# The order of TensorE's small matmuls in a chunked recurrence

## Chip, cores and metric

The kernel runs on the eight cores of one Trainium2 chip. Each core does one prompt sequence of the batch and 16 of the 128 sampled sequences, with all weights, and the cores do not talk to each other. The metric is the device time of the slowest core, in microseconds.

## The reference

One inference step of a two-layer decoder, for a prompt of 8 x 2048 tokens and 128 x 8 sampled tokens, width 1024. Each layer norms its input, multiplies it by `w_in`, and shares the result out to four mixers: a short gated convolution (A), pooling over windows (B), a gated linear recurrence with four heads of 64 (C, HGRN2), and a convolution of width 31 (D). Their outputs, joined, are multiplied by `w_out`, normed and added to the input; then comes a SwiGLU feed-forward. Mixer C is the one that the change touches:

```
q = silu(zq); f = lb + (1-lb) * sigmoid(zf); k = 1 - f; v = zi
S_t = diag(f_t) S_{t-1} + k_t v_t^T;   o_t = S_t^T q_t
# in chunks, with b the running sum of log f inside a chunk:
attn = sum_k q exp(b_t - b_s) k            for s <= t     (scores)
o    = attn v  +  (q exp(b)) S             (value part, state part)
S'   = exp(b_end) S + (k exp(b_end - b))^T v              (state update)
y_c  = headRMSNorm(o) * silu(g)
```

## The kernel before, in words

A core has 2048 prompt tokens and 16 sampled sequences of 8 tokens. They are cut into four tiles of 544 columns: 256 prompt tokens, 32 sampled ones, 256 prompt tokens. The four tiles go through layer 1 and then layer 2, so there are eight groups g = 0 to 7. Activations lie with features on the partitions, weights come in 128 x 1024 units through nine slots of WR, issued by GpSimd.

Every engine has a program of its own, written from lists of steps (`mixer_steps`, `ffn_steps`, `tail_steps`). `schedule(engine)` puts the mixer steps of group i between the feed-forward steps of group i - 1, by the counts in `PLACES`, written out by hand for each engine. Group 0 has no feed-forward beside its mixers, and the last feed-forward has no mixers. Each engine runs its list in order. A `Tally` is a semaphore with the count at which a named event (`then_inc`) is done; `wait_ge` puts a wait into an engine's queue, and leaves it out where that engine has already waited for as high a count of the same semaphore. TensorE, ScalarE and VectorE have one semaphore each (`pe_done`, `act_done`, `dve_done`).

PSUM is two halves of four banks: `pf` for the feed-forward, `pm` for the mixers. `Banks.take` (from line 134) hands out banks of a half to a named group and makes TensorE wait for whoever last reads them.

The recurrence works on a tile in five chunks: 0 to 3 are 128 prompt tokens each, 4 is the 32 sampled tokens. Heads come as two pairs p = 0, 1, of two heads h = 0, 1, which lie on partitions 0 to 63 and 64 to 127. For each chunk there are two steps, each with a part on TensorE (lines 641 and 665), ScalarE (875, 881) and VectorE (1185, 1216):

- `ca(g, ch)`. TensorE transposes K of the chunk into bank 3 (2 matmuls), which ScalarE copies to KTOK. Then it computes scores of K (KT) against Q (QT), both parts of the tile MR, into banks 0 and 1, one for each h. A causal chunk of 128 is done as 64 x 64 (first half of the queries) and 64 x 128 (second half), for each p and h: 8 matmuls. VectorE masks them into AT (`at`).
- `cb(g, ch)`. TensorE computes the output O in bank 3: for each p, two value matmuls V x AT (h = 0, 1: 64 columns of the array each) and one state matmul SBD x QT, 128 x 128, where SBD holds the state of both heads of the pair as a block diagonal. Then the state update U in bank 2: four matmuls KTOK x V, 64 columns each. ScalarE copies O out. VectorE adds U to the state SS, scales it, writes SBD for the next chunk (`sbd`) and scales SS again. Chunk 4 has four sampled sequences: value matmuls ATS x V with 32 rows, eight state matmuls of 8 columns on S0BD, four update matmuls of 256 columns on VBLK.

In `mixer_steps` they stand in this order, with other steps between, and feed-forward steps where `PLACES` puts them: `cv(0), ca(0), ca(1), cv(1), cb(0), ca(2), cb(1), ln1, ca(3), cb(2), ca(4), cb(3), cb(4), hn`. `cv(c)` is the wide convolution (UDX x DWX, bank 2 + c), `ln1` the sums of a layer norm (SQM x ONEB, all four banks), `hn` the head norm (MR x IDOB), which waits for ScalarE's squares of the finished O.

All matmuls go through the helper `matmul`, line 95, and all transposes through line 98; the profile gives those lines, so its rows are to be told apart by their tiles.

Of the kernel before, what the change touches and what calls it, by code (L numbers as in the profile page):

```python
# [319 lines left out]
def build_program():  # L320
# [35 lines left out]
    with ExitStack() as es:  # L356
        def sb(name, shape, dt):
            return es.enter_context(nc.sbuf_tensor(name, shape, dt))
# [34 lines left out]
        KTOK = sb("KTOK", [128, 3, 256], BF16)  # L393
# [3 lines left out]
        SBD = sb("SBD", [128, 2, 128], BF16)  # L397
        S0BD = sb("S0BD", [128, 4, 2, 128], BF16)
        VBLK = sb("VBLK", [32, 2, 2, 4, 64], BF16)
# [9 lines left out]
        def carve(buf, off, shape, dt):  # L409
            n = 1  # L410
            for s_ in shape:
                n *= s_
            n32 = (n * (4 if dt == F32 else 2) + 3) // 4
            assert off % 4 == 0 and off // 4 + n32 <= 8 * W, (off, shape)
            ap = buf[:, off // 4: off // 4 + n32]
            if dt == BF16:
                ap = ap.bitcast(BF16)[:, 0:n]
            if len(shape) == 2:
                ap = ap.rearrange("p (a b) -> p a b", a=shape[0])
            elif len(shape) == 3:  # L420
                ap = ap.rearrange("p (a b c) -> p a b c", a=shape[0], b=shape[1])
            return ap, off + 4 * n32
# [17 lines left out]
        QT, off = carve(MR, 0, [2, W], BF16)  # L440
        KT, off = carve(MR, off, [2, W], BF16)
        O, off = carve(MR, off, [2, W], F32)
# [26 lines left out]
        pe_done, act_done, dve_done = Tally("pe_done"), Tally("act_done"), Tally("dve_done")  # L469
# [15 lines left out]
        mbank, fbank = Banks(PM), Banks(PF)  # L485
# [66 lines left out]
        def tensor(pe):  # L552
# [88 lines left out]
            def ca(g, ch):  # L641
                e = ch % 2
                lo, n = (CHUNK[ch], 128) if ch < 4 else (256, 32)
                f = mbank.take(pe, ("TK", g, ch), 3, 1, act_done, ("ktok", g, ch)).bitcast(BF16)
                pe.wait_ge(id_in, "id")
                for p in range(2):
                    pe.wait_ge(dve_done, ("KT", g, p))
                    t = pe.transpose(f[0:n, p * 128:(p + 1) * 128], KT[:, p, lo:lo + n], IDB)
                t.then_inc(pe_done, ("TK", g, ch))
                f = [mbank.take(pe, ("S", g, ch, h), h, 1, dve_done, ("at", g, ch, h)) for h in range(2)]  # L650
                rows = [slice(h * 64, (h + 1) * 64) for h in range(2)]
                for p in range(2):
                    pe.wait_ge(dve_done, ("QT", g, p))
                    if ch < 4:
                        for h, r in enumerate(rows):
                            pe.matmul(f[h][0:64, p * 128:p * 128 + 64], KT[r, p, lo:lo + 64], QT[r, p, lo:lo + 64], True, True)
                        mm = [pe.matmul(f[h][:, p * 128 + 64:p * 128 + 128], KT[r, p, lo:lo + 128], QT[r, p, lo + 64:lo + 128], True, True)
                              for h, r in enumerate(rows)]
                    else:
                        mm = [pe.matmul(f[h][0:32, p * 128:p * 128 + 32], KT[r, p, lo:lo + 32], QT[r, p, lo:lo + 32], True, True)  # L660
                              for h, r in enumerate(rows)]
                for h in range(2):
                    mm[h].then_inc(pe_done, ("S", g, ch, h))

            def cb(g, ch):
                e = ch % 2
                lo, n = (CHUNK[ch], 128) if ch < 4 else (256, 32)
                f = mbank.take(pe, ("O", g, ch), 3, 1, act_done, ("o", g, ch))
                pe.wait_ge(act_done, ("v", g, ch // 2))
                for p in range(2):  # L670
                    for h in range(2):
                        pe.wait_ge(dve_done, ("at", g, ch, 1))
                        at = AT[:, e, p * 2 + h, :] if ch < 4 else ATS[:, p * 2 + h, :]
                        pe.matmul(f[h * 64:(h + 1) * 64, p * 128:p * 128 + n], V[0:n, ch, p * 128 + h * 64:p * 128 + h * 64 + 64],
                                  at, True, False)
                    if ch < 4:
                        pe.wait_ge(dve_done, ("sbd", g, ch))
                        mm = pe.matmul(f[:, p * 128:(p + 1) * 128], SBD[:, p, :], QT[:, p, lo:lo + 128], False, True)
                    else:
                        pe.wait_ge(dve_done, ("s0bd", g))  # L680
                        for j in range(4):
                            mm = pe.matmul(f[:, p * 128 + 8 * j:p * 128 + 8 * j + 8], S0BD[:, j, p, :],
                                           QT[:, p, lo + 8 * j:lo + 8 * j + 8], False, j == 3)
                mm.then_inc(pe_done, ("O", g, ch))
                pe.wait_ge(act_done, ("ktok", g, ch))
                if ch < 4:
                    f = mbank.take(pe, ("U", g, ch), 2, 1, dve_done, ("ss", g, ch))
                    for p in range(2):
                        for h in range(2):
                            mm = pe.matmul(f[h * 64:(h + 1) * 64, p * 64:(p + 1) * 64],  # L690
                                           KTOK[:, e, p * 128 + h * 64:p * 128 + h * 64 + 64],
                                           V[:, ch, p * 128 + h * 64:p * 128 + h * 64 + 64], True, True)
                    mm.then_inc(pe_done, ("U", g, ch))
                    return
                for p in range(2):
                    f = mbank.take(pe, ("Us", g, p), (2, 0)[p], 1, dve_done, ("st", g, p))
                    pe.wait_ge(dve_done, ("vblk", g, p))
                    for h in range(2):
                        mm = pe.matmul(f[h * 64:(h + 1) * 64, 0:256], KTOK[0:32, 2, p * 128 + h * 64:p * 128 + h * 64 + 64],
                                       VBLK[:, p, h].rearrange("p a b -> p (a b)"), True, True)  # L700
                    mm.then_inc(pe_done, ("Us", g, p))

            def hn(g):
                for p in range(2):
# [240 lines left out]
        def vector(dve):  # L945
# [270 lines left out]
            def cb(g, ch):  # L1216
                if ch == 4:
                    for p in range(2):
                        st = STT[:, g % 2, :, p, :]
                        dve.wait_ge(pe_done, ("Us", g, p))  # L1220
                        dve.wait_ge(dve_done, ("s0bd", g))
                        dve.tt(st, mbank.of(("Us", g, p))[:, 0:256].rearrange("p (a b) -> p a b", a=4), st, ALU.add).then_inc(
                            dve_done, ("st", g, p))
                        dve.wait_ge(dve_done, ("st", g, p))
                        dve.tt(st, st, EBS[:, p, :].unsqueeze(2).broadcast_to([128, 4, 64]), ALU.mult).then_inc(
                            dve_done, ("stf", g, p))
                    return
                dve.wait_ge(pe_done, ("U", g, ch))
                dve.wait_ge(dve_done, ("s0", g) if ch == 0 else ("sn", g, ch - 1))
                dve.tt(SS[:], mbank.of(("U", g, ch))[:, 0:128].rearrange("p (a b) -> p a b", a=2), SS[:], ALU.add).then_inc(  # L1230
                    dve_done, ("ss", g, ch))
                dve.wait_ge(dve_done, ("ss", g, ch))
                dve.tt(SS[:], SS[:], E2[:, :, ch:ch + 1].broadcast_to([128, 2, 64]), ALU.mult).then_inc(dve_done, ("se", g, ch))
                if ch == 3:
                    return
                dve.wait_ge(dve_done, ("se", g, ch))
                for h_ in range(2):
                    r = slice(h_ * 64, (h_ + 1) * 64)
                    dve.tt(SBD[r, :, r], SS[r, :, :], E1[r, :, ch + 1:ch + 2].broadcast_to([64, 2, 64]), ALU.mult).then_inc(dve_done)
                dve_done.mark(("sbd", g, ch + 1))  # L1240
                dve.wait_ge(dve_done, ("sbd", g, ch + 1))
                dve.tt(SS[:], SS[:], E1[:, :, ch + 1:ch + 2].broadcast_to([128, 2, 64]), ALU.mult).then_inc(dve_done, ("sn", g, ch))
# [293 lines left out]
```

## Time and profile before

| | |
|---|---|
| device time, median of 3 runs | 1704.07 us (1703.01 to 1704.48) |
| profiled execution, span of its slowest core (5) | 1706.2 us |
| spans of the eight cores in that execution | 1696.5 to 1706.2 us |
| TensorE matmuls busy | 1605.0 us, 94% of the span |
| VectorE, ScalarE, GpSimd busy | 840.1, 745.1, 516.4 us |
| mean granted TensorE clock, core 5 | 0.979 |

The profile has no second time for its execution beside the span of each core, from the first to the last instruction. It is of one execution, and the numbers below are from core 5. A row of the timeline merges instructions of one kind that follow each other: its start, its length from the first start to the last end, and their number. Matmuls overlap in the array, so the starts are what tells how long TensorE was held. Where two shapes alternate, as the score matmuls do, the merged row names only the first.

### The profile page before, as it was taken

The numbers are of one execution on the slowest core, as the hardware profiler recorded it, in microseconds if no ns is written. First come the engines' busy times: TensorE is split into PE (matmuls) and PEld (weight loads), VectorE is DVE, ScalarE is ACT, GpSimd is POOL, SyncE is SP. The second block draws the span as 40 slices with busy tenths as digits, with TensorE's granted clock in tenths as the row PEclk, the third lists the DMA queues.
The fourth block names the chain that finished last, engine by engine and source line by source line (L and its number), as shares of the span: only waits on it lengthen the run. The fifth ranks groups of instructions, "written<-read, shape, count | busy, mean of one in ns | idle before, by whom it ended". The sixth has DMA issues, their size and how long they took to land.

```text
span 1706.2 us, 37916 instructions; the slowest of 8 cores (1696.5 to 1706.2 us)
## 1 busy us (share of the span) xinstructions
PE 1605.0 (94%) x14064; PEld 1293.4 (76%) x14064; DVE 840.1 (49%) x1790; ACT 745.1 (44%) x1173; POOL 516.4 (30%) x966
## 2 busy tenths in 40 slices
PE   5656999999999999999999999999999999999995
PEld 3434877888878887888778888788877888788884
DVE  5635654435643565355653656534654455535312
ACT  2545356333555325543345335554255533464111
POOL 2401433323234332323423243122233422222220
PEclk9957999999999999999999999999999999999998
DMA  9933998986669968648957698577597974535542
GB/s 219 243 71 105 199 195 177 157 206 208 169 139 196 272 173 207 152 147 240 235 155 170 197 226 199 103 134 225 160 193 175 209 250 141 149 114 166 173 132 95
DMA packets 127059, 301.69 MB, mean 177 GB/s; under 512 B 23424, under 2 KB 36864, under 8 KB 126592
## 3 DMA queue, kind: packets, MB, share of 16 engines
q0 software_dynamic: 90688, 246.67, 60.1%
q1 hardware_dynamic: 36192, 52.60, 9.9%
q8 instruction: 116, 1.90, 0.4%
q14 instruction: 63, 0.52, 0.1%
HBM read 289.30 MB, written 70.97 MB: 211 GB/s over the span
## 4 chain that ended last, share of the span: by engine, by line
PE 82%; ACT 5%; DMA 4%; DVE 4%; issue 2%; SPq 2%; POOL 0%; DVEq 0%; ACTq 0%; POOLq 0%
PE pf L95 52%; PE pm L95 29%; ACT L101 3%; DMA WR<-w_in_u 3%; SPq L131 2%; DVE NTMP L112 1%; ACT RSTM L101 1%; DMA UDX<-FFR 1%; ACT TMPF L101 1%; DVE FFR L104 1%; DMA WR<-w_down_u 1%; DMA XB<-xT 0%; DVE XB L104 0%; ACT FFR L101 0%; DVE HF L112 0%
## 5 line engine op out<-in xcount | busy, mean ns | idle before, releaser
L95 PE MATMUL pf<-HF,WR 128*128 128x272 bf16 x5632 | 675.8, 279 | 7.4 <-ACT TMPF L101 6.7
L95 PEld LDWEIGHTS pf<-HF,WR 128*128 128x128 bf16 x5632 | 546.4, 98 | 118.2 <-issue 16.9
L131 POOL DMA_DIRECT2D WR<-wb x530 | 284.7, 539 | 749.5 <-PE pf L95 483.3
L95 PE MATMUL pf<-ACTB,WR 128*128 128x272 bf16 x2816 | 333.3, 279 | 0.2 <-DMA WR<-w_down_u 0.2
L95 PEld LDWEIGHTS pf<-ACTB,WR 128*128 128x128 bf16 x2816 | 274.4, 98 | 52.3 <-issue 1.9
L95 PE MATMUL pm<-H,WR 128*128 128x272 bf16 x2240 | 272.4, 280 | 18.2 <-DMA WR<-w_in_u 5.0
L104 DVE TENSOR_TENSOR ACTB<-pf,TMPF 128x544 bf16<-128x544 f32 x176 | 127.4, 724 | 295.7 <-PE pf L95 216.6
L95 PEld LDWEIGHTS pm<-H,WR 128*128 128x128 bf16 x2240 | 216.5, 98 | 70.2 <-issue 30.9
L101 ACT ACTIVATE TMPF<-pf 128x544 f32<-128x544 f32 x176 | 109.7, 623 | 308.6 <-PE pf L95 277.2
L101 ACT ACT_TABLE_LOAD x116 | 148.8, 1283 | 72.8 <-PE pm L95 41.3
L101 ACT ACTIVATE MR<-pm 128x544 f32<-128x544 f32 (+4 forms) x184 | 94.7, 524 | 184.9 <-PE pm L95 184.6
L95 PE MATMUL pm<-MIX,WR 128*128 128x272 bf16 x1024 | 122.9, 282 | 2.5 <-ACT MR L101 1.8
L131 POOL DMA_DIRECT2D wb<-WR x174 | 96.1, 552 | 87.7 <-DMA WR<-w_in_u 39.5
L95 PEld LDWEIGHTS pm<-MIX,WR 128*128 128x128 bf16 x1024 | 100.6, 99 | 23.8 <-issue 4.4
L112 DVE SCALAR_TENSOR_TENSOR NTMP<-MR,PAR,RSTM 128x544 f32<-128x544 f32 x64 | 49.9, 779 | 139.4 <-ACT RSTM L101 139.4
L101 ACT ACTIVATE FFR<-pf 128x544 f32<-128x544 f32 x64 | 39.8, 622 | 135.6 <-PE pf L95 135.6
L101 ACT ACTIVATE SQM<-XB 128x544 bf16<-128x544 f32 x128 | 79.8, 652 | 33.5 <-DVE XB L104 24.5
L131 POOL DMA_DIRECT2D WR<-w_down_u x96 | 51.0, 534 | 135.3 <-PE pf L95 80.2
L95 PE MATMUL pm<-SQM,ONEB 128*128 128x272 bf16 x448 | 66.2, 296 | 27.1 <-ACT SQM L101 26.1
L95 PEld LDWEIGHTS pm<-SQM,ONEB 128*128 128x128 bf16 x448 | 42.7, 99 | 44.9 <-issue 37.4
L112 DVE SCALAR_TENSOR_TENSOR NTMP<-FFR,PAR,RSTF 128x544 f32<-128x544 f32 x64 | 49.8, 778 | 49.3 <-ACT RSTF L101 49.3
L112 DVE SCALAR_TENSOR_TENSOR HF<-XB,PAR,RSTM 128x544 bf16<-128x544 f32 x64 | 45.2, 779 | 51.6 <-ACT RSTM L101 51.6
(124 smaller groups left out, 1312.9 us busy)
## 6 DMA issues: line engine op xcount, KB each, us to landing
WR<-wb POOLq DMA_DIRECT2D x498, 256.0 KB, 3.8
wb<-WR POOLq DMA_DIRECT2D x158, 256.0 KB, 7.3
WR<-w_down_u POOLq DMA_DIRECT2D x64, 256.0 KB, 5.9
WR<-w_gate_u POOLq DMA_DIRECT2D x43, 256.0 KB, 6.4
WR<-w_up_u POOLq DMA_DIRECT2D x43, 256.0 KB, 6.7
WR<-w_in_u POOLq DMA_DIRECT2D x40, 256.0 KB, 9.7
XB<-xT SPq DMA_DIRECT2D x32, 272.0 KB, 9.8
x<-FFR SPq DMA_DIRECT2D x32, 272.0 KB, 10.3
```

Source lines behind the costliest of these rows:

```text
L95: return Ins(self.h and self.h.matmul(out, lhsT=lhsT, rhs=rhs, start=start, stop=stop))
L101: return Ins(self.h and self.h.activation(out=out, in_=in_, func=func, **kw))
L104: return Ins(self.h and self.h.tensor_tensor(out=out, in0=in0, in1=in1, op=op))
L112: return Ins(self.h and self.h.scalar_tensor_tensor(out=out, in0=in0, scalar=scalar, in1=in1, op0=op0, op1=op1))
L131: return Ins(self.h and self.h.dma_start(out=out, in_=in_))
```

## The change

On TensorE, in `ca` of chunks 0 to 3, the 64 x 64 score matmuls of both p come first, then the 64 x 128 ones of both p. In `cb` the value matmuls of both p come first, then the state update (with its waits for KTOK and for bank 2, and in chunk 4 for VBLK), then the state matmuls of both p, which now end the group O. The accumulation flags are set accordingly: only the value matmuls of p = 0 start the bank, and only the last state matmul stops it. The wait for `sbd` or `s0bd` stands ahead of the state matmuls, as before. On VectorE one wait is new: before it overwrites SBD for the next chunk it waits for the end of O. The operands, sizes and number of all instructions stay.

```diff
@@ ca, TensorE
                 for p in range(2):
                     pe.wait_ge(dve_done, ("QT", g, p))
+                    for h, r in enumerate(rows if ch < 4 else ()):
+                        pe.matmul(f[h][0:64, p * 128:p * 128 + 64], KT[r, p, lo:lo + 64], QT[r, p, lo:lo + 64], True, True)
+                for p in range(2):
                     if ch < 4:
-                        for h, r in enumerate(rows):
-                            pe.matmul(f[h][0:64, p * 128:p * 128 + 64], KT[r, p, lo:lo + 64], QT[r, p, lo:lo + 64], True, True)
                         mm = [pe.matmul(f[h][:, p * 128 + 64:p * 128 + 128], KT[r, p, lo:lo + 128], QT[r, p, lo + 64:lo + 128], True, True)
                               for h, r in enumerate(rows)]
@@ cb, TensorE
                 pe.wait_ge(act_done, ("v", g, ch // 2))
+                pe.wait_ge(dve_done, ("at", g, ch, 1))
                 for p in range(2):
                     for h in range(2):
-                        pe.wait_ge(dve_done, ("at", g, ch, 1))
                         at = AT[:, e, p * 2 + h, :] if ch < 4 else ATS[:, p * 2 + h, :]
                         pe.matmul(f[h * 64:(h + 1) * 64, p * 128:p * 128 + n], V[0:n, ch, p * 128 + h * 64:p * 128 + h * 64 + 64],
-                                  at, True, False)
-                    if ch < 4:
-                        pe.wait_ge(dve_done, ("sbd", g, ch))
-                        mm = pe.matmul(f[:, p * 128:(p + 1) * 128], SBD[:, p, :], QT[:, p, lo:lo + 128], False, True)
-                    else:
-                        pe.wait_ge(dve_done, ("s0bd", g))
-                        for j in range(4):
-                            mm = pe.matmul(f[:, p * 128 + 8 * j:p * 128 + 8 * j + 8], S0BD[:, j, p, :],
-                                           QT[:, p, lo + 8 * j:lo + 8 * j + 8], False, j == 3)
-                mm.then_inc(pe_done, ("O", g, ch))
+                                  at, p == 0, False)
                 pe.wait_ge(act_done, ("ktok", g, ch))
                 if ch < 4:
-                    f = mbank.take(pe, ("U", g, ch), 2, 1, dve_done, ("ss", g, ch))
+                    fu = mbank.take(pe, ("U", g, ch), 2, 1, dve_done, ("ss", g, ch))
...
+                pe.wait_ge(dve_done, ("sbd", g, ch) if ch < 4 else ("s0bd", g))
                 for p in range(2):
...
+                    if ch < 4:
+                        mm = pe.matmul(f[:, p * 128:(p + 1) * 128], SBD[:, p, :], QT[:, p, lo:lo + 128], False, p == 1)
+                        continue
+                    for j in range(4):
+                        mm = pe.matmul(f[:, p * 128 + 8 * j:p * 128 + 8 * j + 8], S0BD[:, j, p, :],
+                                       QT[:, p, lo + 8 * j:lo + 8 * j + 8], False, p == 1 and j == 3)
+                mm.then_inc(pe_done, ("O", g, ch))
@@ cb, VectorE
                 dve.wait_ge(dve_done, ("se", g, ch))
+                dve.wait_ge(pe_done, ("O", g, ch))
                 for h_ in range(2):
                     r = slice(h_ * 64, (h_ + 1) * 64)
                     dve.tt(SBD[r, :, r], SS[r, :, :], E1[r, :, ch + 1:ch + 2].broadcast_to([64, 2, 64]), ALU.mult).then_inc(dve_done)
```

## Rows read from the trace of the kernel before

**Rows 1.** The page: the chain that ended last, shares of the span by line.
```profile
PE pf L95 52%; PE pm L95 29%; ACT L101 3%; DMA WR<-w_in_u 3%; SPq L131 2%; DVE NTMP L112 1%; ACT RSTM L101 1%; DMA UDX<-FFR 1%; ACT TMPF L101 1%; DVE FFR L104 1%; DMA WR<-w_down_u 1%; DMA XB<-xT 0%; DVE XB L104 0%; ACT FFR L101 0%; DVE HF L112 0%
```

**Rows 2.** Stages: length, busy PE, PEld, DVE, ACT, POOL (instructions), PEclk, DMA share, GB/s.
```profile
0.00:155.00 155.00, 91.76 (x686) 57.62 (x686) 79.60 (x193) 66.46 (x105) 39.27 (x76) 0.84 0.73 170
...
380.00:1560.00 1180.00, 1164.39 (x10349) 950.33 (x10347) 609.86 (x1312) 544.08 (x864) 368.42 (x687) 1.00 0.71 182
```

**Rows 3.** TensorE's waits, 380 to 1500 us: total, times, longest; the first row.
```profile
PE pf L95 <- ACT TMPF L101: 5.0, 11, 0.6
```

**Rows 4.** Groups of TensorE, forms apart: busy us, mean ns of one, idle before.
```profile
L98 PE MATMUL pm<-IDOB,MR 128*128 128x128 bf16 x64 | 9.0, 222 | 2.6 <-DVE FFR L112 1.7 <-ACT MR L101 0.4 <-ACT KTOK L101 0.4
...
L95 PE MATMUL pm<-MR,S0BD 128*128 128x8 bf16 x64 | 4.1, 170 | 0.0
```

**Rows 5.** The tile KTOK on TensorE: durations ns min/median/max of one matmul.
```profile
L95 PE MATMUL pm<-V,KTOK x128: 196/217/263, 93.8 to 1498.2; 128*64 128x64 bf16 x128
L95 PE MATMUL pm<-VBLK,KTOK x32: 267/292/417, 109.9 to 1503.6; 32*64 32x256 bf16 x32
```

**Rows 6.** Timeline, `cb(0)` of group 4: start us, length us, engine, instructions.
```profile
880.44 0.25 PE L95 MATMUL pm<-AT,V 128*64 128x128 bf16 x2
...
880.62 0.23 PE L95 MATMUL pm<-MR,SBD 128*128 128x128 bf16 x1
...
880.78 0.25 PE L95 MATMUL pm<-AT,V 128*64 128x128 bf16 x2
...
880.96 0.23 PE L95 MATMUL pm<-MR,SBD 128*128 128x128 bf16 x1
...
881.12 0.25 PE L95 MATMUL pm<-V,KTOK 128*64 128x64 bf16 x4
...
881.30 2.03 PE L95 MATMUL pf<-HF,WR 128*128 128x272 bf16 x16
```

**Rows 7.** Timeline, the score matmuls of `ca(0)` of group 4 and what follows.
```profile
873.20 0.64 PE L95 MATMUL pm<-MR 64*64 64x64 bf16 x8
873.77 2.03 PE L95 MATMUL pf<-HF,WR 128*128 128x272 bf16 x16
```

**Rows 8.** Timeline, `ca(2)` and the start of `cb(1)` of group 4.
```profile
883.16 0.28 PE L98 MATMUL pm<-IDOB,MR 128*128 128x128 bf16 x2
...
883.37 0.63 PE L95 MATMUL pm<-MR 64*64 64x64 bf16 x8
...
883.54 0.38 ACT L101 ACTIVATE KTOK<-pm 128x256 bf16<-128x256 bf16 x1 [0.78 <-PE pm L98]
...
884.06 0.25 PE L95 MATMUL pm<-AT,V 128*64 128x128 bf16 x2
```

**Rows 9.** Timeline, `cb(4)` of group 4; two rows like the first two stand between.
```profile
901.67 0.20 PE L95 MATMUL pm<-ATS,V 32*64 32x32 bf16 x2
901.80 0.26 PE L95 MATMUL pm<-MR,S0BD 128*128 128x8 bf16 x4
...
902.31 0.40 PE L95 MATMUL pm<-VBLK,KTOK 32*64 32x256 bf16 x4
...
902.64 5.27 PE L95 MATMUL pf<-ACTB,WR 128*128 128x272 bf16 x44
```

**Rows 10.** Timeline, from O of `cb(4)` to the head norm, group 3.
```profile
699.60 0.22 ACT L101 ACTIVATE MR<-pm 128x64 f32<-128x64 f32 x1 [3.77 <-PE pm L95]
...
701.19 1.19 ACT L101 ACTIVATE MR<-MR 128x544 bf16<-128x544 f32 x2
...
702.33 0.63 PE L95 MATMUL pm<-MR,IDOB 128*128 128x272 bf16 x4
```

**Rows 11.** Timeline, SBD written after `cb(0)` and read in `cb(1)`, group 4.
```profile
882.27 0.60 DVE L104 TENSOR_TENSOR SBD<-SS,E 64x128 bf16<-64x128 f32 x2
...
884.24 0.23 PE L95 MATMUL pm<-MR,SBD 128*128 128x128 bf16 x1
```

**Rows 12.** Timeline, group 0: `ln1` behind `cb(1)`.
```profile
98.04 1.97 PE L95 MATMUL pm<-SQM,ONEB 128*128 128x272 bf16 x8 [0.89 <-DVE SS L104]
```

More of the change, by code:

```diff
@@ L669, in cb @@
                 pe.wait_ge(act_done, ("v", g, ch // 2))
+                pe.wait_ge(dve_done, ("at", g, ch, 1))
                 for p in range(2):
                     for h in range(2):
-                        pe.wait_ge(dve_done, ("at", g, ch, 1))
                         at = AT[:, e, p * 2 + h, :] if ch < 4 else ATS[:, p * 2 + h, :]
                         pe.matmul(f[h * 64:(h + 1) * 64, p * 128:p * 128 + n], V[0:n, ch, p * 128 + h * 64:p * 128 + h * 64 + 64],
-                                  at, True, False)
-                    if ch < 4:
-                        pe.wait_ge(dve_done, ("sbd", g, ch))
-                        mm = pe.matmul(f[:, p * 128:(p + 1) * 128], SBD[:, p, :], QT[:, p, lo:lo + 128], False, True)
-                    else:
-                        pe.wait_ge(dve_done, ("s0bd", g))
-                        for j in range(4):
-                            mm = pe.matmul(f[:, p * 128 + 8 * j:p * 128 + 8 * j + 8], S0BD[:, j, p, :],
-                                           QT[:, p, lo + 8 * j:lo + 8 * j + 8], False, j == 3)
-                mm.then_inc(pe_done, ("O", g, ch))
+                                  at, p == 0, False)
                 pe.wait_ge(act_done, ("ktok", g, ch))
                 if ch < 4:
-                    f = mbank.take(pe, ("U", g, ch), 2, 1, dve_done, ("ss", g, ch))
+                    fu = mbank.take(pe, ("U", g, ch), 2, 1, dve_done, ("ss", g, ch))
                     for p in range(2):
                         for h in range(2):
-                            mm = pe.matmul(f[h * 64:(h + 1) * 64, p * 64:(p + 1) * 64],
+                            mm = pe.matmul(fu[h * 64:(h + 1) * 64, p * 64:(p + 1) * 64],
                                            KTOK[:, e, p * 128 + h * 64:p * 128 + h * 64 + 64],
@@ L693, in cb @@
                     mm.then_inc(pe_done, ("U", g, ch))
-                    return
-                for p in range(2):
[L696 to L701, printed above, removed]
+                else:
+                    for p in range(2):
+                        fu = mbank.take(pe, ("Us", g, p), (2, 0)[p], 1, dve_done, ("st", g, p))
+                        pe.wait_ge(dve_done, ("vblk", g, p))
+                        for h in range(2):
+                            mm = pe.matmul(fu[h * 64:(h + 1) * 64, 0:256], KTOK[0:32, 2, p * 128 + h * 64:p * 128 + h * 64 + 64],
+                                           VBLK[:, p, h].rearrange("p a b -> p (a b)"), True, True)
+                        mm.then_inc(pe_done, ("Us", g, p))
+                pe.wait_ge(dve_done, ("sbd", g, ch) if ch < 4 else ("s0bd", g))
+                for p in range(2):
+                    if ch < 4:
[5 more added lines that the diff above has]
+                mm.then_inc(pe_done, ("O", g, ch))
             def hn(g):
```

## The prediction

> **What bounds the kernel now.** Four views, in this order. First the chain that ended last [rows 1]: 82% of the span is TensorE matmuls, in two lines that differ only in the PSUM half they write (pf: feed-forward; pm: mixers). Then the stages [rows 2]: from 380 to 1560 us TensorE is busy 1164.4 of 1180.0 us at a granted clock of 1.00 (2.4 GHz). Before 155 us, where tile 0 has no feed-forward work beside it, it is busy 91.8 of 155.0 us. Third, what TensorE waits for in the steady stretch [rows 3]: the largest item is 5.0 us in 11 waits for ScalarE. So in tiles 1 to 7 a microsecond taken off TensorE's stream is nearly a microsecond off the end, unless it is taken just ahead of a wait. Tile 0 is limited by latencies. Last, the stream itself at the recurrence, one matmul group at a time [rows 4 to 9].
>
> **What a change of shape costs.** A `cb` step of a chunk of 128 tokens is six stretches on TensorE [rows 6]: value pair (tile 128x64), state matmul (128x128), value pair, state matmul, two update pairs (128x64), then feed-forward. Their starts are 880.44, .62, .78, .96, 881.12 and .30: each stretch holds its place 0.16 to 0.18 us although none has a wait before it, and the step takes 881.30 - 880.44 = 0.86 us. Where the shape stays, the next one follows far sooner. Rows 4 and 5 give the length of one instruction; subtract it from the length of a merged row:
> - two 128-column transposes last 0.28 in all, one 0.222: 0.06 us apart [rows 4, 8];
> - the four update matmuls last 0.25 in all, the shortest of them 0.196: the second pair is 0.05 behind the first (64 columns) [rows 5, 6];
> - the sample update: 0.40 in all, shortest 0.267: 0.13 behind (256 columns) [rows 5, 9];
> - the four 8-column state matmuls: 0.26 in all, mean 0.170: 0.03 apart [rows 4, 9].
> The update step leaves for the feed-forward at 881.30 - 881.12 = 0.18, of which 0.05 is its own second pair, so a change of shape after 64 columns costs 0.13.
>
> **The change part by part.**
> 1. `cb`, chunks 0 to 3. New order: value pair, value pair, update pair, update pair, state, state, feed-forward. Value pairs have 128 columns, which this trace never shows twice in a row; between 0.05 (64 columns) and 0.13 (256) I take 0.08. Sum: 0.08 + 0.08 + 0.05 + 0.13 (change to full size) + 0.06 + 0.06 (full size to full size) = 0.46 us instead of 0.86: 0.40 saved. The bounds of the 0.08 put this at 0.30 to 0.46. 28 steps in tiles 1 to 7: 11.2 us (8.4 to 12.9).
> 2. `ca`, chunks 0 to 3. Eight score matmuls alternate 64x64, 64x128, 64x64, 64x128; two of four changes go. The step now takes 873.77 - 873.20 = 0.57 [rows 7], about 0.14 a stretch; two stretches shrink to 0.05: 0.18 saved. But what follows decides whether it counts. Chunk 0 is followed by feed-forward matmuls [rows 7], which wait for nothing. Chunks 2 and 3 are followed at once by `cb`, whose first act is to take bank 3, the one the transposes of this same `ca` wrote and ScalarE must copy out (KTOK): copy 883.54 to 883.92, value pair at 884.06, while the score matmuls were all through by 884.00 [rows 8]. The time from transposes to value pair, 884.06 - 883.16 = 0.90, is that chain and not the score matmuls. Chunk 1 is followed by `cv(1)`, which takes bank 3 too. So only chunk 0 gains: 7 x 0.18 = 1.3 us, and 21 steps (3.8 us) give nothing.
> 3. `cb`, chunk 4 (samples). Now 902.64 - 901.67 = 0.97 [rows 9]. New: value pairs 0.03 apart (they have 32 columns; the 8-column ones are 0.03 apart), 0.03 to the update (same shape), 0.13 between its pairs, then 0.33 - 0.13 = 0.20 for the change to full size, eight 8-column matmuls at 0.03 = 0.24, feed-forward: 0.63. Saved 0.34. But the output group O now ends last, right at the feed-forward's start, instead of ahead of the update pairs: about 0.4 us later against the stream. From O hangs ScalarE's chain copy, MIX, squares (699.60 to 702.38), and the head norm's matmuls stand at 702.33, in time with it [rows 10]. In odd tiles, where only 22 matmuls lie between, I expect a new stall of about 0.2; in even ones there are 44 and the slack holds. Net: 3 x 0.34 + 4 x 0.1 = 1.4 us.
> 4. Waits. VectorE now waits for O before it writes SBD, as the state matmuls still read it. O ends some 0.3 us behind the updates; VectorE works on SS first and comes to SBD at 882.27 [rows 11], 0.97 us after the feed-forward has begun, when O is long done: nothing. Behind that wait are queued only SBD, SS and later ACTB products, and SBD is read at 884.24, 1.37 us after its end at 882.87. The wait for `vblk` moves ahead of the state matmuls, the one for bank 2 ahead of them too; both were satisfied early. If that cover went, each 0.1 us of lateness would cost 0.1 us in 21 places. No instruction is added or dropped, no DMA moves.
> 5. Tile 0. Here TensorE waits anyway: after `cb(1)` 0.89 us for SS [rows 12]. The updates run about 0.6 us sooner in their step (0.5 at full clock, and the granted clock of this stretch is 0.84 on average [rows 2]), so SS, and what hangs on it, moves up by this; O ends about 0.1 sooner in the other steps. I take 0.8 (0 to 2).
>
> Sum: 11.2 + 1.3 + 1.4 + 0.8 = 14.7 us. The profiled execution spans 1706.2 us, 2.1 above the median 1704.1; the sum is a difference, so it goes against either: 1691.5 for such an execution, 1689.4 for the median.
>
> **The rivals.**
> - All of it counts: score pairs shrink also ahead of `cb`, and value pairs follow at 0.06. Then 3.8 + 1.7 more: 20.2 us, 1683.9. Against: the KTOK chain above. Chance 0.05.
> - A repeated pair waits as long as a changed shape: both pairs sit on the same rows and columns of the array, and the second one's weights could have to wait until the first's matmuls are over. Value to value and value to update then cost 0.18 each as now, and only full-size neighbours gain: 0.18 + 0.18 + 0.05 + 0.13 + 0.06 + 0.06 = 0.66 instead of 0.86, 0.20 x 28 = 5.6, about 7 us with the rest: 1697. Against: the update pairs, 0.05 apart; but they are of 64 columns only. Chance 0.08.
> - The order does nothing: the 0.16 to 0.18 is paid per pair, whatever its neighbour. Then 1704. Against: four cases above. Chance 0.04.
> - Slower: VectorE's new wait delays SBD so much that the next `cb` stands. It bites once O ends more than about 1.4 us beyond where SS leaves VectorE free, and to eat 14.7 us and 3.4 more it has to cost 0.86 us in each of 21 places, so O more than 2 us late where rows give 0.3. That is over 1707.5. Chance 0.03.
> The second of these has a page behind it: the Trainium skill, "TensorE: Matmul & The Clock Gate", in its part on packing small matmuls, says that a weight load overlaps running matmuls only when it goes to other rows of the array. By that rule alone the time would be the 1697 of that rival; the update pairs of this trace, same rows and 0.05 us apart, disagree with it as far as they go.
>
> **How the numbers follow.** Forecast 1689.4 with its own range 1685 to 1694, chance 0.80: the bounds of part 1 give -1.7 and +2.8, parts 2, 3 and 5 about 1 each. The range for all, 1684 to 1697, takes in the first rival and the edge of the second. This kernel's measurement can tell about 0.2% (3.4 us) from no change. Faster by more: 0.80 + 0.05 + 0.08 = 0.93, less 0.01 for a pass-through far below the sum: 0.92. Within: 0.05. Slower: 0.03.
>
> **What would show it.** In the profile after: `cb` from first value pair to feed-forward 0.46 us; four value matmuls in one merged row of some 0.32 us; the score row shorter by 0.18, yet transposes to value pair still 0.90; a new wait of about 0.2 us for ScalarE ahead of the head norm in odd tiles; TensorE busy less by some 14 us, its other waits unchanged. The prediction is wrong if a second value pair starts 0.16 or more behind the first, or if waits for SS, ACTB or TMPF grow by as much as the busy time falls.

## The result, and the profile after

The changed kernel takes 1688.05 us (median of 5 runs), against 1704.05 us for the kernel before (median of 5): a ratio of 0.9907, 95% interval 0.9894 to 0.9919, 16.0 us less. The forecast was 14.7 us less. In some executions of every kernel the cores of a die show a lower granted clock and take longer (one of these five, at 0.81 and 1967.5 us); ratios, and the times of the runs below, leave them out. The profiled execution spans 1686.7 us on its slowest core, core 1; the eight cores lie between 1682.4 and 1686.7.

`cb(0)` of group 4 in the timeline, the same step as [rows 6] (start us, length us, engine, instructions):

```profile
873.44 0.30 PE L95 MATMUL pm<-AT,V 128*64 128x128 bf16 x4
873.58 0.23 PE L95 MATMUL pm<-V,KTOK 128*64 128x64 bf16 x4
873.74 0.29 PE L95 MATMUL pm<-MR,SBD 128*128 128x128 bf16 x2
873.86 2.02 PE L95 MATMUL pf<-HF,WR 128*128 128x272 bf16 x16
```

From the first value pair to the feed-forward it is 873.86 - 873.44 = 0.42 us, where it was 0.86. Six stretches have become three, and the two value pairs together hold their place for 0.14 us, less than one of them did before (0.18).

The scores, against [rows 7] and [rows 8]: first `ca(0)`, then `ca(2)` and `cb(1)`, group 4.

```profile
866.43 0.41 PE L95 MATMUL pm<-MR 64*64 64x64 bf16 x8
866.77 2.03 PE L95 MATMUL pf<-HF,WR 128*128 128x272 bf16 x16
...
875.72 0.28 PE L98 MATMUL pm<-IDOB,MR 128*128 128x128 bf16 x2
875.92 0.41 PE L95 MATMUL pm<-MR 64*64 64x64 bf16 x8
...
876.62 0.30 PE L95 MATMUL pm<-AT,V 128*64 128x128 bf16 x4 [0.28 <-ACT KTOK L101]
```

The score row is 0.22 us shorter in both places (0.41 instead of 0.63). Behind `ca(0)` the feed-forward starts at 0.34 instead of 0.57. Ahead of `cb(1)` nothing is won: from transposes to value pair it is 876.62 - 875.72 = 0.90, as before, and the 0.22 us appear in the brackets as a wait for KTOK.

The sample chunk of group 3 and its head norm, against [rows 10], on TensorE and ScalarE:

```profile
691.92 0.23 PE L95 MATMUL pm<-ATS,V 32*64 32x32 bf16 x4
692.00 0.38 PE L95 MATMUL pm<-VBLK,KTOK 32*64 32x256 bf16 x4
692.32 0.36 PE L95 MATMUL pm<-MR,S0BD 128*128 128x8 bf16 x8
692.53 2.71 PE L95 MATMUL pf<-ACTB,WR 128*128 128x272 bf16 x22
692.77 0.22 ACT L101 ACTIVATE MR<-pm 128x64 f32<-128x64 f32 x1 [3.47 <-PE pm L95]
...
695.14 0.39 PE L95 MATMUL pm<-MR,IDOB 128*128 128x272 bf16 x2
695.69 0.39 PE L95 MATMUL pm<-MR,IDOB 128*128 128x272 bf16 x2 [0.15 <-ACT MR L101]
695.92 1.32 PE L95 MATMUL pf<-ACTB,WR 128*128 128x272 bf16 x10
```

The step is 692.53 - 691.92 = 0.61 long, where it was 0.97. But ScalarE copies O out at 692.77, 0.24 us after the feed-forward has begun; before, it did so at 699.60 [rows 10], 0.17 ahead of it. The rows of before that this is measured against:

```profile
698.80 0.20 PE L95 MATMUL pm<-ATS,V 32*64 32x32 bf16 x2
...
699.77 2.72 PE L95 MATMUL pf<-ACTB,WR 128*128 128x272 bf16 x22
...
702.79 5.26 PE L95 MATMUL pf<-ACTB,WR 128*128 128x272 bf16 x44
```

The head norm's second pair now stands 0.55 behind the first, where all four matmuls were one row. From the first value pair to the feed-forward behind the head norm it is 695.92 - 691.92 = 4.00 us, and before it was 702.79 - 698.80 = 3.99: in this odd group the step's gain is gone.

In the even groups, where 44 matmuls lie between, a part of it goes as well. Group 4, before and after:

```profile
907.09 0.61 ACT L101 ACTIVATE SQF<-pf 128x544 bf16<-128x544 f32 x1
907.75 0.63 PE L95 MATMUL pm<-MR,IDOB 128*128 128x272 bf16 x4
908.22 3.99 PE L95 MATMUL pf<-ACTB,WR 128*128 128x272 bf16 x33
...
898.34 0.60 ACT L101 ACTIVATE SQF<-pf 128x544 bf16<-128x544 f32 x1
898.58 0.63 PE L95 MATMUL pm<-MR,IDOB 128*128 128x272 bf16 x4
899.19 3.06 PE L95 MATMUL pf<-ACTB,WR 128*128 128x272 bf16 x25
```

The head norm holds its place for 0.61 us instead of 0.47. SQF is ScalarE's read of feed-forward banks, queued behind its chain from O, and line 742 of the kernel makes the next `down` matmuls wait for it before they write those banks. It ends 0.25 us ahead of them in each even group on all cores, where it was 0.52. From the first value pair to the feed-forward behind the head norm it is 899.19 - 892.87 = 6.32 us (the pair starts at 892.87), and before it was 908.22 - 901.67 = 6.55: of the step's 0.36 us, 0.23 are kept.

VectorE after `cb(0)`, against [rows 11]: SS, SS, then SBD. The first line is the second SS operation of before.

```profile
881.88 0.29 DVE L104 TENSOR_TENSOR SS<-SS,E 128x128 f32<-128x128 f32 x1
...
873.92 0.29 DVE L104 TENSOR_TENSOR SS<-pm,SS 128x128 f32<-128x128 f32 x1 [3.43 <-PE pm L95]
874.32 0.29 DVE L104 TENSOR_TENSOR SS<-SS,E 128x128 f32<-128x128 f32 x1
874.78 0.60 DVE L104 TENSOR_TENSOR SBD<-SS,E 64x128 bf16<-64x128 f32 x2 [0.17 <-DVE SS L104]
```

SBD comes 0.46 behind the second SS operation; before, it came 882.27 - 881.88 = 0.39 behind it. So the new wait costs VectorE about 0.07 us although O has ended by then. SBD ends at 875.38, and its reader in `cb(1)` stands at 876.93.

Last, the stage and the waits of TensorE in the steady stretch, against [rows 2] and [rows 3], and the layer norm of group 0 against [rows 12]:

```profile
380.00:1560.00 1180.00, 1162.13 (x10489) 952.61 (x10488) 617.72 (x1326) 550.71 (x872) 373.67 (x697) 1.00 0.70 185
```

```profile
PE pm L95 <- ACT KTOK L101: 5.7, 18, 0.4
PE pf L95 <- ACT TMPF L101: 4.9, 11, 0.5
```

```profile
98.17 1.06 PE L95 MATMUL pm<-SQM,ONEB 128*128 128x272 bf16 x4 [0.62 <-DVE SS L104]
```

In the same 1180 us TensorE now gets through 10489 matmuls instead of 10349. Its wait for TMPF has not grown. The wait for KTOK is new here: 5.7 us in 18 places, three a group. About 1 us of it, ahead of `cv(1)`, stood there before without a named releaser; the rest is where most of the scores' gain went.

### The profile page after: what moved, and what is told of

Read it like the earlier page. It is cut to its first block, busy times and chain, and to the rows that moved or that the text cites. A ratio compares the mean times of both kernels' runs of the same rounds, so it can differ in the third digit from the quotient of the medians.

```text
span 1686.7 us, 37948 instructions; the slowest of 8 cores (1682.4 to 1686.7 us)
## 1 busy us (share of the span) xinstructions
PE 1582.3 (94%) x14064; PEld 1280.3 (76%) x14064; DVE 838.8 (50%) x1790; ACT 744.2 (44%) x1173; POOL 516.9 (31%) x966
## 4 chain that ended last, share of the span: by engine, by line
PE 83%; ACT 7%; DVE 5%; issue 3%; DMA 1%; SPq 1%; DVEq 0%; ACTq 0%
PE pf L95 53%; PE pm L95 30%; ACT L101 3%; SPq L131 1%; ACT RSTM L101 1%; DVE NTMP L112 1%; DMA XB<-xT 1%; ACT TMPF L101 1%; DVE H L112 1%; ACT MR L101 1%; ACT KTOK L101 1%; DVE FFR L104 1%; DVE MR L112 0%; ACT FFR L101 0%; DMA UDX<-FFR 0%
```

## The experiments

To take a part's share from a trace, I use a stretch without group 0 and the tail: from the first ATS matmul of group 1 to that of group 7, median of the eight cores. It holds six groups. Most cores lie within half a microsecond of the median, single ones up to 5 us above it, and the one kernel that was traced twice gave 1215.0 and 1215.4; so a difference of half a microsecond between two runs says little. The stretch is 1231.3 us in the kernel before (core 5, with a transfer 2.9 us late, is at 1236.1) and 1219.3 in the changed one: 12.0 less. What comes ahead of it, from a core's first instruction, fell from 265.4 to 261.6 us, and what comes behind it is 203.4 in both.

Times of runs are medians. Each stands beside the kernel before on the same chip: 1703.2 us for the first four runs, 1702.6 for the two that change the kernel before's bank, the first of the two on the changed kernel's bank and "O first", 1702.0 for the others. The runs that start from the kernel before carry VectorE's new wait too; where O ends ahead of the updates it is left out, as VectorE has already waited for the updates, which stand later on the same semaphore.

**Only the chunks of 128 in `cb`.** Scores and the sample chunk as before.

```diff
+ cb = new order for ch < 4; old order for ch == 4
  ca: old order
```

> Only cb of the chunks 0 to 3 in the new order (value, update, state); scores and the sample chunk as before. The changed kernel's cb step is 0.42 us long (873.44 to 873.86) against 0.86. Theory (each change of shape costs, cb carries the gain): 28 x 0.44 = 12.3 us plus some 0.9 in group 0, so about 1691. If the gain came from elsewhere (the scores or the sample chunk), this kernel would stay above 1697.

Measured: 1689.3 us, ratio 0.9921 (0.9899 to 0.9942); the stretch 1221.5, 9.8 less. The step is 0.42 long here too:

```profile
874.15 0.30 PE L95 MATMUL pm<-AT,V 128*64 128x128 bf16 x4
874.29 0.23 PE L95 MATMUL pm<-V,KTOK 128*64 128x64 bf16 x4
874.45 0.29 PE L95 MATMUL pm<-MR,SBD 128*128 128x128 bf16 x2
874.57 0.63 PE L95 MATMUL pf<-HF,WR 128*128 128x272 bf16 x4
```

24 steps at 0.44 would be 10.6; of the missing 0.8 a wait for a copy of VectorE into FFR has 0.7 (2 times in the steady stretch, where the kernel before has it not at all on core 5). Why that copy comes late was not looked into. This part carries the change.

**Only the order of the scores.**

```diff
+ ca: new order
  cb: old order
```

> Only the order of the score matmuls is new. Theory (only chunk 0's are free of the KTOK copy behind bank 3): the score rows shorten by about 0.21 us in all 32 steps, but the end moves by 7 x 0.2 = 1.4 us, so about 1702.6, and the wait for KTOK ahead of the value pairs grows by 0.21 each. Rival (all of it counts): 28 x 0.2 = 5.9 us, 1698.

Measured: 1701.4 us, ratio 0.9990 (0.9980 to 1.0001); the stretch 1230.0, 1.3 less, and 6 x 0.22 = 1.3. `ca(2)` and `cb(1)` in its timeline:

```profile
882.27 0.28 PE L98 MATMUL pm<-IDOB,MR 128*128 128x128 bf16 x2
882.48 0.41 PE L95 MATMUL pm<-MR 64*64 64x64 bf16 x8
883.17 0.25 PE L95 MATMUL pm<-AT,V 128*64 128x128 bf16 x2 [0.28 <-ACT KTOK L101]
```

Again 0.90 from transposes to value pair. The part by itself is too small for the timing to tell from nothing, and the trace shows why: one step in four keeps its gain.

**Only the sample chunk.**

```diff
+ cb = new order for ch == 4; old order for ch < 4
  ca: old order
```

> Only cb of the sample chunk in the new order. Theory: the step is about 0.35 us shorter in seven groups, kept in the even ones (3 x 0.35), and more than lost in the odd ones, where O ends later and ScalarE's squares let the head norm wait: net 0 to 1 us, 1703 to 1704. Rival (no chain hangs on O): 7 x 0.35 = 2.5 us, 1701.5.

Measured: 1703.2 us, ratio 1.0001 (0.9990 to 1.0012); the stretch 1230.6, 0.7 less, which is what three even groups at 0.23 keep. No change in time that can be measured. The three parts' shares of the stretch, 9.8 + 1.3 + 0.7 = 11.8, add up to the whole change's 12.0.

**Two changes of shape put back.** The same instructions as the changed kernel, one state matmul ahead of the updates.

```diff
+                if ch < 4:
+                    pe.wait_ge(dve_done, ("sbd", g, ch))
+                    pe.matmul(f[:, 0:128], SBD[:, 0, :], QT[:, 0, lo:lo + 128], False, False)
                 pe.wait_ge(act_done, ("ktok", g, ch))
...
-                        mm = pe.matmul(f[:, p * 128:(p + 1) * 128], SBD[:, p, :], QT[:, p, lo:lo + 128], False, p == 1)
+                        if p == 1:
+                            mm = pe.matmul(f[:, p * 128:(p + 1) * 128], SBD[:, p, :], QT[:, p, lo:lo + 128], False, True)
```

> The changed kernel with the first of the two state matmuls of a chunk moved ahead of the updates: value, value, state, update, update, state. Same instructions, two changes of shape more. Theory (a change of shape costs 0.12 to 0.18 more than a neighbour of the same shape): the step goes from 0.42 to about 0.62 us, 28 x 0.20 = 5.6 us above the changed kernel, about 1693.6. Rival (the gain was in something other than the shapes, as waits or VectorE's start on SS): no more than 1 us, 1688 to 1689.

Measured: 1695.8 us, ratio 0.9957 (0.9943 to 0.9972); the stretch 1224.1, 4.8 more than the changed kernel's. The step:

```profile
877.88 0.30 PE L95 MATMUL pm<-AT,V 128*64 128x128 bf16 x4
878.11 0.23 PE L95 MATMUL pm<-MR,SBD 128*128 128x128 bf16 x1
878.27 0.25 PE L95 MATMUL pm<-V,KTOK 128*64 128x64 bf16 x4
878.46 0.23 PE L95 MATMUL pm<-MR,SBD 128*128 128x128 bf16 x1
878.52 0.74 PE L95 MATMUL pf<-HF,WR 128*128 128x272 bf16 x5
```

0.64 us by these rows, 0.22 more, and 24 x 0.22 = 5.3, of which the stretch shows 4.8. From the first value pair to the feed-forward the kernel before changes shape five times, the changed kernel once: four changes less, 0.44 us. This one changes three times: two more, 0.22 us, with the waits and VectorE's early start left in place. The median is 2 us above what was expected, and the stretch has none of it; where it lies stays open.

The shape is what counts here, and not the PSUM bank: in the changed kernel the updates go to another bank than the values ahead of them, in the same shape, and follow 0.06 us later; before, the state matmul went to the same bank as the values, in another shape, and was held as long as at any other change (0.18).

**VectorE's wait moved ahead of its chain.**

```diff
-                dve.wait_ge(pe_done, ("U", g, ch))
+                dve.wait_ge(pe_done, ("O", g, ch))
...
-                dve.wait_ge(pe_done, ("O", g, ch))
```

> The changed kernel with VectorE's wait for O moved ahead of its whole state chain (ahead of adding U to SS), so that SBD is written some 0.3 us later. It tests the rival by which the wait on O slows the kernel. Theory (SBD is over 1 us early in groups 1 to 7): nothing there; in group 0, where the layer norm behind cb(1) waits for SS, up to 0.3 us: 1688 to 1688.5. Rival (the state chain is near its limit): 21 x 0.3 = 6 us, 1694.

Measured: 1688.2 us, ratio 0.9916 (0.9901 to 0.9932); the stretch 1219.4, the same to 0.1. The test is a mild one: SBD starts 1.06 us behind the feed-forward instead of 0.92, so 0.14 later and not 0.3, as the wait no longer costs anything behind SS. That the state chain has more room than this is read from the trace: SBD ends 1.55 us ahead of its reader (875.38 and 876.93).

**The KTOK copy's bank: the kernel before.** Transposes of chunks 1 to 3 in bank 2.

```diff
-                f = mbank.take(pe, ("TK", g, ch), 3, 1, act_done, ("ktok", g, ch)).bitcast(BF16)
+                f = mbank.take(pe, ("TK", g, ch), 3 if ch in (0, 4) else 2, 1, act_done, ("ktok", g, ch)).bitcast(BF16)
```

> The kernel before, with one thing changed: the transposes of chunks 1, 2 and 3 go to bank 2 instead of bank 3, so that cv(1) and the value pairs of cb(1) and cb(2) no longer wait for the KTOK copy. Theory (in the kernel before that copy ends 0.13 us after the score matmuls would let the value pair start, 0.17 ahead of cv): 14 x 0.13 + 7 x 0.17 = 3 us, about 1701. Rival (the gap behind the scores is a change of shape and a wait that cost nothing): 1704, no change.

Measured: 1699.5 us, ratio 0.9974 (0.9960 to 0.9988); the stretch 1228.0, 3.3 less. The value pair of `cb(1)` comes 0.77 us after the transposes (880.30 and 881.07) instead of 0.90.

**The same with the scores in the new order.** Edit as above, and `ca` in the new order.

> The kernel before with the scores in the new order and those transposes in bank 2. Theory (the KTOK copy is what swallowed the scores' gain): now all 28 steps keep their 0.2 us, 5.6 us below the same kernel with the scores in the old order, and about 8.6 us below the kernel before: 1695.5. Rival (the scores' order is worth little by itself): 1700 to 1701.

Measured: 1692.9 us, ratio 0.9950 (0.9926 to 0.9975); the stretch 1222.8, 5.3 less than with the old scores, and 24 x 0.22 = 5.3. With the bank out of the way the scores' order is worth 5.3 us, with the bank in the way 1.3.

**The same bank in the changed kernel**, run twice; the first has a single execution that counts, 1682.4 us, and so no ratio.

> The changed kernel with those transposes in bank 2. Theory: cv(1) no longer waits (0.39 us in seven groups, 2.7 us); ahead of cb(1) and cb(2) the wait does not go but moves behind the value pairs, to the updates, which take bank 2, so only the value pairs' 0.13 us are won there (14 x 0.13 = 1.8 us). Together 4.5 us under the changed kernel, about 1683.5. Rival (all of the wait goes): 2.7 + 14 x 0.34 = 7.5 us, 1680.5. Other rival (a wait only moves on, nothing won): 1688.

> The changed kernel with the transposes of chunks 1 to 3 in bank 2, once more, beside the two that build on it, as the first time few of its executions were undisturbed. Its trace then showed the wait of cv(1) gone and the wait for KTOK moved behind the value pairs (value pair 872.65, updates 873.00). Theory as before: 3.5 to 4.5 us under the changed kernel, 1683.5 to 1684.5.

Measured in the second: 1682.7 us, ratio 0.9886 (0.9870 to 0.9901); the stretch 1215.4, 4.0 less than the changed kernel. In the first one's timeline, `ca(1)` and `cv(1)`, then `ca(2)` and `cb(1)`:

```profile
865.69 0.41 PE L95 MATMUL pm<-MR 64*64 64x64 bf16 x8
866.03 1.91 PE L95 MATMUL pm<-UDX,DWX 128*32 128x512 bf16 x32
...
872.10 0.28 PE L98 MATMUL pm<-IDOB,MR 128*128 128x128 bf16 x2
872.31 0.41 PE L95 MATMUL pm<-MR 64*64 64x64 bf16 x8
872.65 0.30 PE L95 MATMUL pm<-AT,V 128*64 128x128 bf16 x4
873.00 0.25 PE L95 MATMUL pm<-V,KTOK 128*64 128x64 bf16 x4
```

The convolution follows the scores at 0.34 with no wait. The value pair now comes 0.55 after the transposes, but the updates 0.90 after them: the wait has moved one stretch on, as bank 2 is theirs.

**O first in the odd sample chunks**, on top of that bank.

```diff
 cb(g, 4) for odd g: values, then
+                    pe.wait_ge(dve_done, ("s0bd", g))
+                    (eight S0BD matmuls; O is complete here)
                 pe.wait_ge(act_done, ("ktok", g, ch))
                 (updates as before, and nothing behind them)
```

> As the changed kernel with transposes in bank 2, and in the odd groups' sample chunk the state matmuls ahead of the updates again (values, states, updates), so that O ends before the updates. Theory (ScalarE's chain from O to the squares sets the head norm in odd groups): the head norm's waits of some 0.3 to 0.5 us go, at the price of one more change of shape: 4 x 0.3 = 1.2 us below the kernel it is built on. Rival: the chain is held by something else, 0 to 0.5 us above it.

Measured: 1682.0 us, ratio 0.9864 (0.9830 to 0.9899); the stretch 1214.5, 0.5 to 0.9 less than with the bank alone (1215.0 and 1215.4). The time is not lower by more than the runs scatter. The head norm of group 3 is one row again:

```profile
691.95 0.63 PE L95 MATMUL pm<-MR,IDOB 128*128 128x272 bf16 x4
```

From the first value pair to the feed-forward behind the head norm groups 3 and 5 take 3.81 us instead of 4.00, group 1 takes 3.88: 0.5 us for the three, where 0.3 each was expected.

**One score pair in place of two**, on top of that. It also computes the scores of the first 64 queries against the last 64 keys, which nothing reads. `n_` is 128 here.

```diff
-                        pe.matmul(f[h][0:64, p * 128:p * 128 + 64], KT[r, p, lo:lo + 64], QT[r, p, lo:lo + 64], True, True)
-                        mm = [pe.matmul(f[h][:, p * 128 + 64:p * 128 + 128], KT[r, p, lo:lo + 128], QT[r, p, lo + 64:lo + 128], True, True)
+                    mm = [pe.matmul(f[h][0:n_, p * 128:p * 128 + n_], KT[r, p, lo:lo + n_], QT[r, p, lo:lo + n_], True, True)
                           for h, r in enumerate(rows)]
```

> The version with transposes in bank 2 and the state matmuls first in odd sample chunks, and with each 64x64 and 64x128 score pair merged into one pair 64x128 of 128 columns (it computes a quarter of the scores in vain, the ones that the mask never reads): 4 score matmuls instead of 8 and no change of shape within them. Theory: about 0.11 us less in each ca, all of it in chunks 0 and 1 (14 x 0.11 = 1.5 us), none in chunks 2 and 3, whose updates wait for KTOK anyway: about 1681 against 1682.6. Rival (more columns cost more than the change of shape they save): 1683 or above.

Measured: 1680.4 us, ratio 0.9872 (0.9855 to 0.9890); the stretch 1213.2, 1.3 less. Behind `ca(0)` of group 4 the feed-forward starts at 0.22 instead of 0.34, and 12 x 0.12 = 1.4.

**State ahead of the updates where the updates wait**: `cb` of chunks 1 and 2, on top of that.

```diff
 for ch in (1, 2), behind the values:
+                pe.wait_ge(dve_done, ("sbd", g, ch))
+                (two SBD matmuls; O is complete here)
                 pe.wait_ge(act_done, ("ktok", g, ch))
                 (updates)
```

> As the one with merged scores, and in cb of chunks 1 and 2 the state matmuls ahead of the updates: one change of shape more per step, but it fills the time in which the updates wait for the KTOK copy. Theory: from transposes to feed-forward 1.08 us instead of 1.20 (value pair at 0.44, state at 0.67, updates at 0.90, the end of the copy), 14 x 0.12 = 1.7 us, about 1679.5. Rival (fewest changes of shape is always best): 0.16 more in 14 places, 1683.

Measured: 1678.9 us, ratio 0.9863 (0.9847 to 0.9878), the lowest of all; the stretch 1211.4, 1.8 less. From transposes to feed-forward it is 1.08 us for `ca(2)` and `cb(1)` and 1.14 for `ca(3)` and `cb(2)`, both 1.21 before this edit, so these steps account for 1.2 of the 1.8. `ca(2)` and `cb(1)`:

```profile
868.45 0.28 PE L98 MATMUL pm<-IDOB,MR 128*128 128x128 bf16 x2
868.66 0.28 PE L95 MATMUL pm<-MR 64*128 64x128 bf16 x4
868.87 0.30 PE L95 MATMUL pm<-AT,V 128*64 128x128 bf16 x4
869.11 0.29 PE L95 MATMUL pm<-MR,SBD 128*128 128x128 bf16 x2
869.35 0.25 PE L95 MATMUL pm<-V,KTOK 128*64 128x64 bf16 x4
869.53 2.03 PE L95 MATMUL pf<-HF,WR 128*128 128x272 bf16 x16
```

The updates stand at 0.90 after the transposes once more, the end of the KTOK copy. The state matmuls lie in what was a wait, so one more change of shape costs nothing there.

## Why the prediction was right, and where it missed

- **TensorE's stream sets the end in tiles 1 to 7.** Right. TMPF's wait stayed at 4.9 us, and the part run alone that frees 10.6 us in the stretch gave 9.8. The 0.7 us wait for FFR was not foreseen. The lines of [rows 1] add up to 81%, not 82.
- **`cb`, chunks 0 to 3: 0.40 a step.** The mechanism was right, the term a little small: 0.44, so 12.3 us instead of 11.2. The second value pair is 0.08 behind the first, as taken (0.30 - 0.22), but the updates follow it at 0.06 and their own second pair at 0.03, where 0.08 and 0.05 were taken.
- **`ca`: only chunk 0 gains.** Right, and tested both ways: 1.3 us in six groups with the KTOK bank in the way, 5.3 without. The size was 0.22 and not 0.18.
- **The sample chunk.** The step lost 0.36 instead of 0.34, but the account of what follows it missed. O's lateness cost the odd groups all of the gain (4.00 us against 3.99, where 0.1 was to be kept), as the second pair of the head norm had less slack than the first. And the even groups' slack did not hold: behind O hangs not only the head norm but also SQF, whose bank the feed-forward needs, and 0.23 us are kept instead of 0.34. Net about 0.7 us in seven groups instead of 1.4; the chunk run alone gave 0.7 in the stretch.
- **VectorE's wait.** Right on the end of O; its own price, 0.07 us on VectorE, was left out, and is hidden.
- **Group 0.** Group 1's first ATS matmul comes 3.8 us sooner (265.4 to 261.6), of which group 1's own steps have 4 x 0.44 + 0.22 = 2.0. The 1.8 left are group 0's, where 0.8 was taken. The cores of one execution lie up to 5 us apart there, and the part was not isolated, so this is rough. SS's wait fell from 0.89 to 0.62.
- **The sum.** 12.0 us in the stretch and 3.8 ahead of it make 15.8, beside 16.0 by the medians. The parts missed in both directions: chunks of 128 and group 0 gave about 1 us more each, the sample chunk and the wait for FFR took 0.7 each. That the total came within 1.3 us of the forecast is in part luck.
- **What the profile would show.** One point of that list was wrong. TensorE's busy time was to fall by some 14 us with its other waits unchanged; it fell by 22.7, from 1605.0 to 1582.3, and the wait for KTOK grew by 5.7 in the steady stretch. The score matmuls get shorter in all 28 steps, so part 2 itself says that busy time falls by more than the end moves.

Of the rivals, "all of it counts" falls with the scores run alone (1701.4, not 1698). Its price was also added up wrong: value pairs at 0.06 instead of 0.08, twice in 28 steps, are 1.1 us and not 1.7. "A repeated pair waits as long as a changed shape" falls with the rows of `cb(0)`: value pair to value pair 0.08, not 0.18. The Trainium skill, "TensorE: Matmul & The Clock Gate", in its part on packing small matmuls, has the weight load overlap running matmuls only when it goes to other rows of the array. These pairs go to the same rows, and the measurement decides against that rule here. "The order does nothing" falls with the split state matmuls, where the stretch pays 4.8 us for it. "Slower by VectorE's wait" falls with the result itself, and the early wait adds nothing in the stretch.

## What to carry to other kernels

On a stream of small matmuls, count the changes of array shape, each of which holds the next matmul here for 0.13 to 0.18 us from the start of the last (of 64 or 128 columns) instead of 0.03 to 0.08, and sort by shape before trimming instructions. Then ask of each step what follows it: a step that is followed by a wait on a copy keeps nothing, until the copy's bank is moved or other work is put in the gap, and there one more change of shape is free. Whatever is moved to the end of its group is late for its reader, so look at the chain that hangs on it, and at what else that chain's engine has queued behind it. All of this was measured in one kernel whose TensorE is 94% busy.

## What the hardware showed

- The first repeat after a change of shape comes later than the next ones. The second update pair was 0.05 us behind the first when its shape was new, and is 0.03 behind now that value pairs of that shape stand ahead of it; the second value pair is 0.08 behind the first, and the updates 0.06 behind it.
- A change of shape costs about the same whether rows and columns of the array change or only columns: 128x128 to 64x64, transposes to scores, is 875.92 - 875.72 = 0.20 less the transposes' own 0.06, so 0.14. Inside the scores only the columns change, 64x64 to 64x128: with each two pairs merged into one of 128 columns, the score part falls from 0.34 us (866.77 - 866.43) to 868.87 - 868.66 = 0.21, though it streams as many columns one behind the other. The Trainium skill, "TensorEngine Tiling (Array Packing)", key properties, says that changing the tiling mode drains TensorE. The split state matmuls agree with it as far as a price shows, 0.22 us for two changes more; no trace shows the drain itself.
